# Residual input of the output projection: added by three TensorE products with an identity instead of a VectorE add of a channel-major copy

## What was changed

- The host no longer passes x_channels, and xT is gone. Instead GpSimd loads x by token rows (96 tokens in the partitions) into x1 itself, as soon as the memory is free, before it stores the rows of x1. SyncE no longer waits for the attention's end ahead of the loads of w_o.
- Behind the 48 products of each W_O tile, TensorE adds the residual into the same accumulator: three float32 products, each with the 96 x 128 block of x1 as weights and the 96 x 96 identity as the moving side.
- The add on VectorE is gone. ScalarE copies the accumulator to yT and then writes x1TH from the accumulator; VectorE takes x1TL from the accumulator.
- An accumulator is given back at x1TL instead of yT, and the second signal of a tile's end (half_done) comes after the three products.

```diff
-            sp.wait_ge(oa_ready, H)
-            for b in range(2):
-                sp.wait_ge(kv_out[b], 64 * (H // 2))
-            for f in range(FT):
-                sp.dma_start(xT[:, f, :, :], xT_v[:, f, :, :]).then_inc(x_again, 16)
@@ gpsimd
+            pool.wait_ge(oa_ready, H)
+            for b in range(2):
+                pool.wait_ge(kv_out[b], 64 * (H // 2))
+            pool.dma_start(x1[:, 0:2, :], xp).then_inc(x_again, 16)
+            pool.dma_start(x1[0:TAIL, 2, :], xp_tail).then_inc(x_again, 16)
+            pool.dma_start(x1[TAIL:TB, 2, :], x_sample[0]).then_inc(x_again, 16)
             for first, last in X1_PARTS:
@@ scalar
-                a.wait_ge(yT_ready, m + 1)
+                a.wait_ge(half_done, 2 * (T_WO + m + 1))
+                a.activation(yT[:, m % 2, :], acc[m % 2][:, 0:T], ACT.Copy).then_inc(yT_ready, 1)
                 need(a, logit_ps, m - 1)
-                a.activation(x1TH[:, m % 2, :], yT[:, m % 2, :], ACT.Copy).then_inc(x1TH_ready, 1)
+                a.activation(x1TH[:, m % 2, :], acc[m % 2][:, 0:T], ACT.Copy).then_inc(x1TH_ready, 1)
@@ tensor, wo(m)
-                    pe.wait_ge(yT_ready, m - 1)
+                    pe.wait_ge(x1TL_ready, m - 1)
                 dst = acc[b][:, 0:T]
...
-                    ins = pe.matmul(dst, lo, hH[:, k, :], start=False, stop=(k == KT - 1), skip_group_check=True)
-                    if kk == 7:
+                    ins = pe.matmul(dst, lo, hH[:, k, :], start=False, stop=False, skip_group_check=True)
+                    if kk == 7 and half == 0:
                         ins.then_inc(half_done, 1)
+                if m == 0:
+                    pe.wait_ge(x_again, 48)
+                for f in range(FT):
+                    ins = pe.matmul(acc[b][:, f * TB:(f + 1) * TB], x1[:, f, m * P:(m + 1) * P],
+                                    ident[0:TB, 0:TB], start=False, stop=True, skip_group_check=True)
+                ins.then_inc(half_done, 1)
@@ vector
-                if m == 0:
-                    v.wait_ge(x_again, 48)
-                v.wait_ge(half_done, 2 * (T_WO + m + 1))
-                v.tensor_tensor(yT[:, m % 2, :].rearrange("p (f t) -> p f t", f=FT),
-                                acc[m % 2][:, 0:T].rearrange("p (f t) -> p f t", f=FT), xT[:, :, m, :],
-                                ALU.add).then_inc(yT_ready, 1)
+                v.wait_ge(yT_ready, m + 1)
                 v.wait_ge(x1TH_ready, m + 1)
-                v.tensor_tensor(x1TL[:, m % 2, :], yT[:, m % 2, :], x1TH[:, m % 2, :].bitcast(F32),
+                v.tensor_tensor(x1TL[:, m % 2, :], acc[m % 2][:, 0:T], x1TH[:, m % 2, :].bitcast(F32),
                                 ALU.subtract).then_inc(x1TL_ready, 1)
```

More of the change, by code:

```diff
@@ L159, in peeled, with build @@
         body(i)
-def build(nc, x_prompt, x_sample, x_channels, cache_k, cache_v, state_conv, state_lru, norm1_g, w_in, conv_w,
+def build(nc, x_prompt, x_sample, cache_k, cache_v, state_conv, state_lru, norm1_g, w_in, conv_w,
           conv_b, lru_wa, lru_ba, lru_wx, lru_bx, lru_lambda, w_pa, w_pb, w_o, norm2_g,
@@ L282, in build @@
     at_x1 = here[0]
-    x1_all = sb("x1_all", [P, FT, D])
-    x1 = x1_all[0:TB, :, :]
-    xT = x1_all[:, :, :].rearrange("p f (m c) -> p f m c", c=P)[:, :, :, 0:TB]
+    x1 = sb("x1", [TB, FT, D])
     at_wrs = here[0]
@@ L359, in build @@
     assert max(end1, end2, end3) <= nc.sbuf_usable_end, (end1, end2, end3, nc.sbuf_usable_end)
-    xT_v = x_channels.rearrange("f m p t -> p f m t")
     xp = x_prompt[0, 0:2 * TB, :].rearrange("(f p) d -> p f d", p=TB)
@@ L2187, in _ @@
                     first += NG * width
-INS = ["x_prompt", "x_sample", "x_channels", "cache_k", "cache_v", "state_conv", "state_lru", "norm1_g", "w_in",
+INS = ["x_prompt", "x_sample", "cache_k", "cache_v", "state_conv", "state_lru", "norm1_g", "w_in",
        "conv_w", "conv_b", "lru_wa", "lru_ba", "lru_wx", "lru_bx", "lru_lambda", "w_pa", "w_pb", "w_o",
@@ L2204 @@
     arrays, args = {}, []
-    rows = np.concatenate([inputs["x_prompt"][0], inputs["x_sample"][0]])
-    inputs["x_channels"] = rows.reshape(FT, TB, KT, P).transpose(0, 2, 3, 1)
     for name in INS:
```

## What the kernel has to compute

```python
h = rmsnorm(x, norm1_g)
q, k, v, xb, yg, ga, gb = jnp.split(h @ w_in, splits, axis=-1)
o_a = sb_attention(q, k_all, v_all, q_offset)          # stick-breaking attention, 16 heads
o_b = jax.nn.gelu(yg) * rg_lru(causal_conv(xb))
mixed = sigmoid(ga) * (o_a @ w_pa) + sigmoid(gb) * (o_b @ w_pb)
x = x + mixed @ w_o                                    # the stage of the change
x = x + hmoe(rmsnorm(x, norm2_g))                      # 16 experts, 4 groups, top 1 group, top 2 experts in it
return rmsnorm(x, final_norm_g), k, v, last conv rows, last lru state
```

## The kernel as it stood

| | before |
|---|---|
| device time, median of 3 | 1651.49 us (1650.85 to 1652.5) |
| time of the profiled execution | 1651.49 us |
| its span in the profile | 1649.7 us |
| mean granted TensorE clock | 0.997 |
| TensorE (PE) busy | 1592.1 us, 97% |
| VectorE (DVE) busy | 716.8 us, 43% |
| ScalarE (ACT) busy | 636.1 us, 39% |
| GpSimd (POOL) busy | 141.4 us, 9% |
| DMA | 400.05 MB, mean 243 GB/s |
| TensorE's share of the chain that ended last | 73% |
| DMA's share of that chain | 11% |

### Profiler output for the unedited kernel

How to read it: one execution, slowest core, us unless ns; L and a number is a source line. 1 busy time by engine, 2 the same in 40 slices (tenths; PEclk the granted TensorE clock), 3 DMA queues, 4 the chain that set the end, 5 groups by cost and what they waited for, 6 DMA issues and landing times.

```text
span 1649.7 us, 28066 instructions
## 1 busy us (share of the span) xinstructions
PE 1592.1 (97%) x10937; PEld 1288.8 (78%) x10937; DVE 716.8 (43%) x1136; ACT 636.1 (39%) x1094; POOL 141.4 (9%) x193
## 2 busy tenths in 40 slices
PE   7999999999999999999999999999999999899896
PEld 7999999999999999999999999999633334323221
DVE  5888887344444454444444444554311110110111
ACT  6666665333344444444443333544211111201212
POOL 1644441000000000000000000000000000000000
PEclk9999999999999999999999999999999999999998
DMA  9565556655765566557476558996899999999995
GB/s 220 141 162 157 147 158 181 169 153 164 202 178 158 149 178 182 145 154 192 87 200 172 153 159 198 264 320 201 338 410 404 422 420 421 421 420 421 421 422 237
DMA packets 411578, 400.05 MB, mean 243 GB/s; under 512 B 26625, under 2 KB 384369, under 8 KB 386769
## 3 DMA queue, kind: packets, MB, share of 16 engines
q1 hardware_dynamic: 398528, 385.41, 71.8%
q0 software_dynamic: 2544, 8.85, 1.4%
q10 hardware_dynamic: 10432, 4.79, 1.1%
HBM read 389.51 MB, written 13.43 MB: 244 GB/s over the span
## 4 chain that ended last, share of the span: by engine, by line
PE 73%; DMA 11%; ACT 5%; issue 5%; DVE 4%; SPq 1%; POOL 1%; ACTq 0%; DVEq 0%; POOLq 0%
PE bank L1220 15%; PE bank L1222 15%; PE bank L1221 15%; PE bank L1446 13%; DMA raw<-in_expert_w_up 7%; DMA raw<-in_expert_w_down 3%; PE bank L1472 2%; PE bank L1408 2%; PE bank L1406 2%; PE bank L1407 2%; ACT wH L772 1%; ACT L838 1%; PE bank L1336 1%; DVE rc L1750 1%; DVE hs L1762 1%
## 5 line engine op out<-in xcount | busy, mean ns | idle before, releaser
L1220 PE MATMUL bank<-hH,wH 128*128 128x288 f32 x1792 | 539.0, 301 | 6.0 <-ACTq L840 2.8
L1222 PE MATMUL bank<-hH,wL 128*128 128x288 f32 x1792 | 530.9, 296 | 0.0
L1675 DVE TENSOR_TENSOR wL<-ring,wH 128x1024 fp32r<-128x1024 f32 x320 | 387.8, 1229 | 326.3 <-ACT wH L772 317.7
L1221 PE MATMUL bank<-hL,wH 128*128 128x288 f32 x1792 | 523.0, 292 | 0.0
L772 ACT ACTIVATE wH<-ring 128x1024 fp32r<-128x1024 f32 x319 | 334.2, 1057 | 479.9 <-PE bank L1222 436.9
L1220 PEld LDWEIGHTS bank<-hH,wH 128*128 128x128 f32 x1792 | 336.8, 188 | 12.8 <-issue 7.0
L1221 PEld LDWEIGHTS bank<-hL,wH 128*128 128x128 f32 x1792 | 341.2, 190 | 0.3
L1222 PEld LDWEIGHTS bank<-hH,wL 128*128 128x128 f32 x1792 | 336.0, 187 | 0.0
L1446 PE MATMUL bank<-raw,hgs 128*64 128x512 f32 x1024 | 244.5, 601 | 20.3 <-DMA raw<-in_expert_w_up 14.4
L1446 PEld LDWEIGHTS bank<-raw,hgs 128*64 128x64 f32 x1024 | 65.6, 136 | 157.4 <-issue 102.3
L1220 PE MATMUL bank<-oH,wH 128*128 128x288 f32 x512 | 151.8, 296 | 0.5 <-DVE oL L1774 0.5
(11 more groups left out here) (319 smaller groups left out, 1507.7 us busy)
## 6 DMA issues: line engine op xcount, KB each, us to landing
raw<-in_expert_w_up SPq DMA_DIRECT2D x128, 1024.0 KB, 27.0
ring<-in_w_in SPq DMA_DIRECT2D x111, 1024.0 KB, 7.1
raw<-in_expert_w_down SPq DMA_DIRECT2D x64, 1024.0 KB, 27.1
ring<-in_w_pb SPq DMA_DIRECT2D x16, 1024.0 KB, 9.2
ring<-in_w_pa SPq DMA_DIRECT2D x16, 1024.0 KB, 9.4
ring<-in_w_o SPq DMA_DIRECT2D x16, 1024.0 KB, 7.5
cK<-in_cache_k SPq DMA_DIRECT2D x16, 256.0 KB, 3.0
cV<-in_cache_v SPq DMA_DIRECT2D x16, 256.0 KB, 3.3
```

What stands on the lines that cost most here:

```text
L1220: pe.matmul(dst, hi, rH[:, k, :], start=(k == 0), stop=False)
L1221: pe.matmul(dst, hi, rL[:, k, :], start=False, stop=False)
L1222: ins = pe.matmul(dst, lo, rH[:, k, :], start=False, stop=(k == KT - 1))
L1675: v.tensor_tensor(lo[:, :, :], ring[slot][:, 8 * half:8 * half + 8, :], hi[:, :, :].bitcast(F32), ALU.subtract).then_inc(lo_ready, 1)
```

## A guess before measuring

The prediction took TensorE to bound the kernel in W_O. From 1651.5 us it added 6.2 for the 48 products and took off 0.1 for the hand-off: 1657.6 us, range 1654.6 to 1660.4.

## Measured

Slower: a run takes 0.63% more time than it did.

| | before | after |
|---|---|---|
| device time, median of 4 runs each | 1651.99 us | 1664.39 us |
| range | 1650.85 to 1655.06 us | 1662.29 to 1665.26 us |
| span of the profiled execution | 1649.7 us | 1660.5 us |
| TensorE busy | 1592.1 us, 10937 instructions | 1605.9 us, 11033 instructions |
| VectorE busy | 716.8 us | 709.9 us |

The kernel is slower. The ratio is 1.0063, 95% interval 1.0051 to 1.0076, which is 8.4 to 12.6 us. It is taken over more runs than the table has (15 of the kernel after, median 1662.99 us), so it is smaller than the 12.4 us between the medians of the table; the spans of the two profiles differ by 10.8 us. The prediction was 1657.6 us, range 1654.6 to 1660.4.

What follows compares the result with a forecast made beforehand.

Steps and rivals of the forecast that it cites:

- What bounds the stage: In W_O's sixteen tiles TensorE is busy for all of every microsecond, so VectorE's add was hidden.
- The price of one product: On TensorE in W_O, each new float32 product costs about 0.13 us: 0.39 us a tile, 6.2 us for sixteen.
- The interpolation by columns: The new products' 96 columns were priced between five columns (0.103 us each) and 128 (0.143 us each).
- The hand-off: At the last tile, two ScalarE copies replace VectorE's add and ScalarE's x1TH (0.93 us in turn), giving back 0.1 us.
- The load of x and the later release: Around W_O, GpSimd's early load and the accumulator's release a tile before its next use cause no TensorE wait.
- The way to the end: After W_O, the experts' weight stream goes full only once x1 is stored and gathered, so the delay reaches the end whole.
- The rival: In the experts' stage, pieces fetched ahead let DMA swallow the delay, ending at 1651.4 us; within 0.2% had chance 0.12.

## Afterwards

### Why the prediction was wrong: the direction held, the price of a product did not

**The main cause of the outcome.** The change puts 48 float32 products with 96 x 128 weights onto TensorE in a stage where TensorE was busy for 100.00 of 100 us. Each of them leaves two records, each with a weight load of its own, and a product adds 0.222 us (a tile takes 7.61 us instead of 6.94, for three products). Sixteen tiles make 10.7 us, and the kernel is slower by a ratio of 1.0063 (8.4 to 12.6 us). With these 48 products alone left out, and everything else of the change kept, the kernel took 1651.45 us against 1651.92 before, ratio 0.9995 (0.9985 to 1.0005).

**What bounds the stage: right.** The prediction said that TensorE sets the pace and that the add on VectorE was hidden. VectorE's busy time fell from 50.68 to 42.62 us in 100 us of W_O, and no tile became shorter: with the add gone and the products left out too, a tile took 6.94 us as before.

**The price of one product: wrong, and the step that failed.** The prediction took 0.13 us a product, 6.2 us in all, with 5.0 and 6.9 us as bounds. It read groups of eight records in the trace as eight products: 0.82 us for those of five columns, 1.14 us for those of 128. They were four products each. The chain of the kernel before shows it where four transposes and four products of five columns stand in two equal loops of the source (`for e in range(EPG)`, four rounds); those of 128 columns come from a loop of four rounds too (`for kk in range(4)`):

```profile
1187.80 0.48 PE bank L1461 x4
1188.28 0.82 PE bank L1465 x8
```

Four transposes are four records, four float32 products are eight. Read so, the same rows give 0.205 us for five columns and 0.285 for 128, and 48 products between 9.8 and 13.7 us. The measured 10.7 us lies inside, and the sum would have been about 1661 to 1665 us, where the kernel came out at 1664.39. The instruction counts after agree: 11033 - 10937 = 96 more for 48 products.

The Trainium skill, page "Perfetto Trace Analysis", section "Engine Utilization", divides the array's output rate by two for FP32_LOW_HIGH. Two records for one float32 product would fit that, but no row here names this mode.

The page "FP8 and Floating Point Precision" of the Trainium skill, section "TensorE Precision Notes", states four passes for true FP32. The trace has two records a product, and it does not show that a record is one pass: a float32 record of 128 columns adds 0.143 us, more than the 0.13 us of the tile's own products with 288 columns, which leave one record each.

**What sets that price.** It is not the number of moving columns, from 8 to 96: with each product cut from 96 moving columns to 8 the kernel still took 1662.39 us, ratio 1.0064, and a tile still 7.62 us. The weight loads fit it: six of them pass at one every 0.11 us, with 8 columns as with 96, and two of those make 0.222 us. With the products in bfloat16, which leave one record each with a weight load of 98 instead of 192 ns, a tile grew by 0.21 us instead of 0.67 (0.071 us a product) and the kernel took 1654.89 us, ratio 1.0016. No run changed the weights alone, so the loads as the cause of the price are inferred. The interpolation by columns that the prediction made between 5 and 128 had little ground below 96 columns; at 128 a product does cost more, 0.285 us.

**The hand-off: right.** At the last tile two ScalarE copies replace VectorE's add and one ScalarE copy. 0.1 us was forecast as given back; the trace has 0.15 us (1.48 to 1.33 us from the start of yT to the product for the logits).

**The load of x and the later release: right.** They were forecast to cost nothing. GpSimd issued the load at 857.4 us, some 190 us before W_O. No wait of TensorE appears around them, and with the products left out nothing is left of the loss.

**The way to the end: right.** The prediction said that the experts' stage, though its transfers run at a DMA share near 1, starts with TensorE and so passes the delay on. It starts 11.1 us later and the span is 10.8 us longer; with the products taken twice it starts 20.6 us later and the kernel took 1674.41 us, ratio 1.0136. The rival, a stage of transfers that swallows the delay, fell with that.

### What to carry to other kernels

Before a row of the trace is used as a price, count the records that one instruction of the source leaves, in a loop whose length is known: a float32 product left two here, a float32 transpose and a product of fp32r (the type of the split weight tiles) or bfloat16 one. An add moved from an engine with half its time free to the one that is always busy costs its full price there, and three float32 products with the identity are a dear add: 0.67 us a tile against none, since VectorE's 0.44 us was hidden. Where the next stage begins at an event behind the busy engine, as here, its own bound by transfers need not absorb the delay.

### What the runs showed of the hardware

- A float32 product with 96 x 128 weights costs the same with 8 as with 96 moving columns (a tile of 7.62 and of 7.61 us): 0.222 us, in which two weight loads are recorded with 192 ns each.
- The same product from bfloat16 words, read with a stride of two out of float32 memory, has one weight load of 98 ns. Three of them lengthen a tile by 0.21 us, of which 0.07 us falls on the product behind them (0.20 instead of 0.13 us), so 0.071 us for one holds for three in such a place.
- A cut from 96 to 8 moving columns moves time and saves none while other products follow: the six records add 0.57 us instead of 0.64, and the product behind them takes 0.24 us instead of 0.17.
- Two ScalarE copies in a row that both read the accumulator, 0.41 and 0.40 us long, start 0.31 us apart (1169.33 and 1169.64 us).
